# Hybrid decoder block on 8 cores: a tenth weight place, three gate/up pieces multiplied in fp32, identity products between waits, and level products over reachable columns

## The chip, the cores and the metric

The kernel runs on all 8 cores of one Trainium2 chip. Each core has TensorE (PE), VectorE (DVE), ScalarE (ACT), GpSimd (POOL) and SyncE (SP) and reads from the chip's HBM. The metric is device time in microseconds of the slowest core; the kernel before takes 269.73 us (median of 3 runs, 269.46 to 270.7). The program is the same on all cores; each computes 128 of the 1024 tokens, and no core talks to another.

## The reference

```python
a = rmsnorm(h, ln_mix);  z = a @ w_in                      # 1024 -> q,k (256 each), v,g (512 each), 16 ranks, u (512)
gk = log_sigmoid(g_lr @ w_gate_lr + b_gate) / 16           # log forget gate of each step and key channel
o = gla_chunked(q, k, v, gk)                               # S_t = diag(exp gk_t) S_{t-1} + k_t^T v_t ;  o_t = q_t S_t
o = rmsnorm(o, gla_norm) * silu(g_out)
y = multiscale_pool(u)                                     # trailing means over 2, 4, 8, 16 tokens less the token, linear map
h = h + concat(o, y) @ w_out
f = rmsnorm(h, ln_ffn)
h = h + (silu(f @ w_ffn_gate) * (f @ w_ffn_up)) @ w_ffn_down     # 1024 -> 2816 -> 1024
e = rmsnorm(h, ln_ple)
h = h + sigmoid(e @ w_ple_gate) * (p @ w_ple_proj)
out = rmsnorm(h, ln_final)
```

All data is fp32; the sequence has 1024 tokens, the model width is 1024, there are 4 heads of 64 key and 128 value channels.

## The kernel before

**Two parts for each factor.** Products go through TensorE in the type fp32r. To keep precision each fp32 factor is split into a high part, rounded by ScalarE (`*_hi`, L430 for weights), and a low part, the rest, by VectorE (`*_lo`, L648 for weights). `three` (L986) then makes three products: high times high, low times high, high times low.

**Weights** come as 49 pieces of 128 x 2048 fp32 (1 MB): q, u0, u1, g0, g1, v0, v1, o0, o1, pp, o2, o3, then of each of 11 chunks of the feed-forward part a gate/up piece for the first 512 input channels (`ga`), one for the last 512 (`gb`) and a down piece (`d`), and last pg0 to pg3. The raw piece lands in one of nine places of 16 KB a partition and is split there. SP issues nearly all DMAs from one queue in the written order; ahead of each it waits until the place is free (`freed`, L308), so a wait holds all that stands behind it. A piece's rounding and its split stand at written places of ScalarE's and VectorE's programs (`piece_high`, `piece_low`), and TensorE waits for the split (`piece_ready`, L995). The order on each engine is written by hand; waits are on semaphores.

**Stage 1, tiles.** A core needs the state of the attention that all earlier tokens leave. It goes over its own tile (s = 0) and the seven before it (s = 1 to 7). For each tile `keys(s)` makes the keys and gate ranks from the transposed tile (`xt`, two buffers, loaded by `tile_t`), VectorE scales them (`key_take`), `rank_turn` and `gates` make the gate's argument, `soften` and `gate_log` its logarithm, `suffix_sums` sums it, `decayed` weighs the keys with it, and `state_sums(s)` (TensorE, L1035) multiplies them with the token tile (`xk`, four buffers, loaded by `tile_k`) and adds up in banks 0 to 3. `tile_k(s)` for s > 4 waits for `state_sums(s-4)` (`m_done`). The own tile's attention inside 128 tokens is made by eight levels (L1103): each level is a product of decayed queries and decayed keys for a pair of heads, and VectorE copies from it the entries that a mask names (`pair_take`, L711). A level with step s concerns only queries in the upper half of each block of 2s tokens. u, g and v of the own tile are made in between (`own`), u also for a halo of tokens (UH), and the pooled part (PO, Y).

**Stage 2.** When the sums are complete (`mt_filled`), they are multiplied by v's weights into the state (`s_filled`), the output follows, then the output projection o0 to o3, and the residual.

**Stage 3, the feed-forward part.** `gate_up(c, 0)` and `gate_up(c, 1)` (L1234) make 256 gate and 256 up columns of chunk c from `ga` and `gb`; ScalarE applies silu, VectorE multiplies (`gu`), `gu_turn` transposes, ScalarE and VectorE split the result, and `down(c, n)` adds to the output. TensorE interleaves chunk c + 1's gates with chunk c's down products. Then the per-layer embedding and the last norm.

The lines around the order of the tiles in SP's queue:

```python
            piece("g1")
            piece("v1")
            tile_t(6)
            tile_k(5)
            tile_t(7)
            tile_k(6)
            tile_k(7)
            for name in PIECES[AT["o0"]:]:
```

## Time and profile before

| | |
|---|---|
| median of 3 runs | 269.73 us |
| the profiled execution | 269.85 us |
| its span, slowest core | 268.0 us |
| the other cores | 264.0 to 267.7 us |
| TensorE busy | 239.8 us (89%) |
| VectorE busy | 204.0 us (76%) |
| ScalarE busy | 172.5 us (64%) |
| moved by DMA | 64.29 MB, mean 240 GB/s |

Times in rows count from the start of the span. A row of a timeline has start, duration, engine, line, operation and the tiles; what stands in brackets is how long the engine was idle before it and what released it. A matmul with fp32 factors is recorded as two passes, one with fp32r as one. TensorE's rows overlap, so the distance between starts is what a product costs. Most products have the line of a helper (L984), as have splits of pieces; tiles tell them apart.

### The profile page before, as it was taken

How to read it: one execution, taken by the hardware profiler on the slowest of the kernel's cores; microseconds unless marked ns; L12 is line 12 of the kernel's file. 1: busy time of each engine (PE TensorE's matmuls, PEld its weight loads, DVE VectorE, ACT ScalarE, POOL GpSimd, SP SyncE). 2: the span in 40 equal slices, each digit the busy share in tenths (PEclk: the TensorE clock that was granted, in tenths of full speed). 3: DMA queues.
4: the chain of work that ended last, by engine and by line, in shares of the span. 5: the costliest groups of instructions: out<-in, count | busy, mean ns of one | idle time of the engine just before them, and what ended most of it. 6: DMA issues, size and time to landing. Idle time of an engine off the chain costs nothing.

```text
span 268.0 us, 3287 instructions; the slowest of 8 cores (264.0 to 268.0 us)
## 1 busy us (share of the span) xinstructions
PE 239.8 (89%) x1236; PEld 192.8 (72%) x1236; DVE 204.0 (76%) x275; ACT 172.5 (64%) x227; POOL 1.3 (0%) x9
## 2 busy tenths in 40 slices
PE   7978989999669979999997898799999999988960
PEld 3568578879558868999775686588888888866740
DVE  0688699977088498548876999988988899864944
ACT  3579796062596455398286696757787676657563
POOL 1000000000000000000000000000000000000000
PEclk9999995999959999999999999999999999999995
DMA  6998999349500730436899999999999999993002
GB/s 155 293 361 251 339 327 309 101 161 246 196 26 0 247 148 0 157 159 274 245 300 319 350 340 347 344 342 334 360 339 350 338 357 298 314 355 136 2 0 78
DMA packets 11906, 64.29 MB, mean 240 GB/s; under 512 B 1473, under 2 KB 2514, under 8 KB 5618
## 3 DMA queue, kind: packets, MB, share of 16 engines
q1 hardware_dynamic: 11602, 63.80, 71.7%
q10 hardware_dynamic: 288, 0.28, 0.3%
q8 instruction: 10, 0.16, 0.3%
q14 instruction: 6, 0.05, 0.1%
HBM read 63.54 MB, written 0.52 MB: 239 GB/s over the span
## 4 chain that ended last, share of the span: by engine, by line
PE 53%; DVE 24%; DMA 8%; ACT 8%; issue 4%; SPq 1%; DVEq 0%; ACTq 0%
PE pb L984 51%; DVE w_lo L648 12%; DMA xk_raw<-x_k 4%; DMA h<-x_k 4%; ACT w_hi L430 2%; DVE xt_lo L636 1%; ACT xk_sq L440 1%; PE pb L1251 1%; DVE k_lev L767 1%; DVE h L900 1%; PE pb L1225 1%; DVE h L964 1%; DVE sig L962 1%; DVE y_out L966 0%; ACT sig L598 0%
## 5 line engine op out<-in xcount | busy, mean ns | idle before, releaser
L648 DVE TENSOR_TENSOR w_lo<-w_raw,w_hi 128x2048 fp32r<-128x2048 f32 x48 | 108.8, 2286 | 8.8 <-ACT w_hi L430 8.6
L430 ACT CAST w_hi<-w_raw 128x2048 fp32r<-128x2048 f32 x48 | 90.3, 1909 | 1.2 <-DMA w_raw<-w 1.2
L984 PE MATMUL pb<-w_hi,f_hi 128*128 128x512 f32 x88 | 35.5, 403 | 1.4 <-DVE w_lo L648 1.3
L984 PE MATMUL pb<-w_lo,f_hi 128*128 128x512 f32 x88 | 34.5, 393 | 0.0
L984 PE MATMUL pb<-w_hi,f_lo 128*128 128x512 f32 x88 | 34.4, 390 | 0.0
L984 PE MATMUL pb<-wk_hi,xt_hi 128*128 128x272 f32 x64 | 21.3, 333 | 6.7 <-DVE xt_lo L636 6.7
L984 PEld LDWEIGHTS pb<-w_hi,f_hi 128*128 128x128 f32 x88 | 16.5, 188 | 5.2 <-DVE w_lo L648 1.7
L984 PEld LDWEIGHTS pb<-w_lo,f_hi 128*128 128x128 f32 x88 | 16.5, 188 | 3.7
L984 PE MATMUL pb<-wk_hi,xt_lo 128*128 128x272 f32 x64 | 19.1, 298 | 0.0
L984 PE MATMUL pb<-wk_lo,xt_hi 128*128 128x272 f32 x64 | 19.0, 298 | 0.0
L984 PE MATMUL pb<-w_hi,gu_hi 128*128 128x512 f32 x44 | 17.6, 401 | 1.5 <-DVE gu_lo L940 1.5
L984 PEld LDWEIGHTS pb<-w_hi,f_lo 128*128 128x128 f32 x88 | 16.6, 188 | 3.3
L984 PEld LDWEIGHTS pb<-wk_hi,xt_hi 128*128 128x128 f32 x64 | 12.7, 199 | 8.5 <-issue 6.5
L984 PE MATMUL pb<-w_lo,gu_hi 128*128 128x512 f32 x44 | 17.4, 396 | 0.0
L984 PE MATMUL pb<-w_hi,gu_lo 128*128 128x512 f32 x44 | 17.4, 395 | 0.0
L984 PE MATMUL pb<-kd_hi,xk_hi 128*128 128x256 f32 x56 | 16.5, 294 | 0.0
L582 ACT CAST gu_hi<-pb 128x256 fp32r<-128x256 f32 x11 | 4.1, 373 | 18.7 <-PE pb L1251 18.7
L984 PE MATMUL pb<-kd_lo,xk_hi 128*128 128x256 f32 x56 | 15.6, 279 | 0.0
L984 PE MATMUL pb<-kd_hi,xk_lo 128*128 128x256 f32 x56 | 15.6, 279 | 0.0
L475 ACT ACTIVATE log_var<-var 128x1 f32<-128x1 f32 (+2 forms) x13 | 2.6, 200 | 16.9 <-DVE var L618 16.9
L984 PE MATMUL pb<-w_hi,xg_hi 128*128 128x512 f32 (+1 forms) x32 | 12.8, 400 | 0.7 <-DVE w_lo L749 0.7
L984 PEld LDWEIGHTS pb<-wk_hi,xt_lo 128*128 128x128 f32 x64 | 12.8, 200 | 0.5 <-issue 0.2
(178 smaller groups left out, 476.5 us busy)
## 6 DMA issues: line engine op xcount, KB each, us to landing
w_raw<-w SPq DMA_DIRECT2D x49, 1024.0 KB, 10.8
xt_raw<-x_t SPq DMA_DIRECT2D x7, 512.0 KB, 7.5
xk_raw<-x_k SPq DMA_DIRECT2D x7, 512.0 KB, 8.5
wk_raw<-w_k SPq DMA_DIRECT2D x2, 544.0 KB, 8.9
xg_raw<-x_t SPq DMA_DIRECT2D x1, 512.0 KB, 5.0
h<-x_k SPq DMA_DIRECT2D x1, 512.0 KB, 10.5
c_sums<-sums SPq DMA_DIRECT2D x1, 512.0 KB, 7.8
c_masks<-masks SPq DMA_DIRECT2D x1, 512.0 KB, 7.1
```

The source lines that it names most:

```text
L430: A.copy(w_hi[s][:], w_raw[s][:]).then_inc(w_high, 1)
L440: A.activation(xk_sq[i][:], xk_raw[i][:], ACT.Square, accum_out=ss[:, s:s + 1]).then_inc(squared, 1)
L582: A.copy(gu_hi[c % 3][:], pb[6 + c % 2][:, 0:FB]).then_inc(gu_high, 1)
L636: V.tensor_tensor(xt_lo[s % 2][:], tile_raw(s), xt_hi[s % 2][:].bitcast(F32), ALU.subtract).then_inc(xt_low, 1)
L648: V.tensor_tensor(w_lo[s][:], w_raw[s][:], w_hi[s][:].bitcast(F32), ALU.subtract).then_inc(w_low, 1)
L767: V.tensor_tensor(k_lev[:, a, :].rearrange("p (l j) -> p l j", l=NL - 1), e_lev[:, a, 0:(NL - 1) * P].rearrange("p (l j) -> p l j", l=NL - 1),
L900: V.tensor_tensor(h[:, half(n)], h[:, half(n)], pb[n][:], ALU.add).then_inc(ready, 1)
L962: V.tensor_tensor(sig[:, half(n)], sig[:, half(n)], pb[2 + n][:], ALU.mult).then_inc(ple_ready, 1)
L964: V.tensor_tensor(h[:, half(n)], h[:, half(n)], sig[:, half(n)], ALU.add).then_inc(h3_ready, 1)
L984: return nc.tensor.matmul(bank, left, right, start=start, stop=stop, skip_group_check=True)
L1225: i = nc.tensor.transpose(pb[6 + n][:, k * P:(k + 1) * P], h[:, (4 * n + k) * P:(4 * n + k + 1) * P], ident)
L1251: i = nc.tensor.transpose(pb[6 + c % 2][:, k * P:(k + 1) * P], gu[c % 2][:, k * P:(k + 1) * P], ident)
```

## The change

- **Places.** The 16 KB in which the level factors lie (LEV0) become a tenth place for weights. Pieces o0, o1, pp, o2, o3 get places so that all five can land before `mt_filled`; the mixed output, `e`, `f` and squares move to other buffers.
- **gb0, gb1, gb2** are no longer split: no rounding on ScalarE, no split on VectorE; TensorE multiplies the raw piece with the unsplit `f_raw` in fp32, one product of 512 columns where there were three.
- **Identity products** of 256 columns fill TensorE's program: 3 after `keys(3)`, 3 after level round 0, 3 after round 1, 4 after round 2; and 3 products of 512 columns on zeros ahead of `keys(1)`.
- **Levels** 0 to 6 stream only the 64 reachable columns. VectorE's masked copies go over all four heads at once, 8 in all in place of 16.
- **Order.** `state_sums(1)` stands ahead of the halo product, `tile_k(5)` ahead of v1; o0 and o1 go between the last tiles; some of VectorE's and ScalarE's steps for tiles 4 to 7 swap.

```diff
+WHOLE = ('gb0', 'gb1', 'gb2')
+PARTED = {n: i for i, n in enumerate([n for n in PIECES if n not in WHOLE])}
-CYCLE = (0, 1, 2, 5, 3, 4, 6, 7, 8)
+MIX_SLOTS = (0, 1, 2, 3, 4, 0, 1, 2, 9, 5, 3, 4)
+CYCLE = (6, 7, 8, 0, 1, 2, 9, 5, 3, 4)
...
                 elif name == "g1":
-                    sp.wait_ge(pair_taken, 2 * NL)
+                    sp.wait_ge(pair_taken, NL)
+                elif s == 9:
+                    sp.wait_ge(pair_taken, NL)
...
             piece("g1")
+            tile_k(5)
             piece("v1")
             tile_t(6)
-            tile_k(5)
+            piece("o0")
             tile_t(7)
             tile_k(6)
+            piece("o1")
             tile_k(7)
-            for name in PIECES[AT["o0"]:]:
+            for name in PIECES[AT["pp"]:]:
...
-                if 2 <= s < TILES:
+                if s < 5 and s != 1:
                     tile_square(s)
-                if s < TILES:
+                if s < 5:
                     token_high(s)
                 if s >= 3:
                     suffix_exp(s - 2)
-                if 2 <= s < TILES:
+                if 2 <= s < 5:
                     root_guess(s)
                 if s >= 3:
                     decayed_high(s - 2)
                 if s == 2:
                     tile_high(s + 1)
+                if 5 <= s < TILES:
+                    tile_square(s)
+                    token_high(s)
+                    root_guess(s)
...
-            piece_high("pp")
             piece_high("o2")
+            piece_high("o3")
...
-            piece_high("o3")
+            piece_high("ga0")
...
-            for name in ("ga0", "gb0", "ga1", "gb1"):
+            for name in ('ga1',):
                 piece_high(name)
...
                 if c < CHUNKS - 2:
                     piece_high(f"ga{c + 2}")
-                    piece_high(f"gb{c + 2}")
+                    if c:
+                        piece_high(f"gb{c + 2}")
...
+                dve.wait_ge(pair_filled, 2 * f + 2)
+                heads = attn[:].rearrange("p r a i -> p (r a) i")
+                filled = two_banks[f % 2][:].rearrange("p (n l i) -> p n l i", n=HEADS, l=2)
+                for l in range(2):
+                    lev = 2 * f + l
+                    if lev:
+                        dve.wait_ge(pair_taken, lev)
+                    if lev == NL - 1:
+                        V.copy_predicated(heads, c_masks[:, lev:lev + 1, :].broadcast_to([P, HEADS, P]).bitcast(U32),
+                                          filled[:, :, l, :]).then_inc(pair_taken, 1)
+                    else:
+                        s, b = LEVELS[lev], P // (2 * LEVELS[lev])
+                        V.copy_predicated(heads.rearrange("p n (b two s) -> p n b two s", two=2, s=s)[:, :, :, 1, :],
+                                          later(c_masks[:, lev, :], lev).unsqueeze(1).broadcast_to([P, HEADS, b, s]).bitcast(U32),
+                                          filled[:, :, l, 0:P // 2].rearrange("p n (b s) -> p n b s", s=s)
                                           ).then_inc(pair_taken, 1)
...
             rank_take(4)
-            variance(5, D)
             decayed(3)
             decayed_low(3)
+            variance(5, D)
             tile_low(6)
...
             piece_low("v1")
             decayed(7)
             decayed_low(7)
+            piece_low("o0")
             scaled_take("V", v_tok[:], 0)
-            piece_low("o0")
+            piece_low("o1")
...
-            piece_low("o1")
+            piece_low("pp")
...
-            piece_low("pp")
             piece_low("o2")
+            piece_low("o3")
...
-            for name in ("o3", "ga0"):
+            for name in ("ga0",):
                 piece_low(name)
...
-            piece_low("gb0")
             variance(R_F, D)
             piece_low("ga1")
             root(R_F)
-            piece_low("gb1")
...
                     piece_low("ga2")
-                    piece_low("gb2")
...
             def piece_ready(name):
-                pe.wait_ge(w_low, AT[name] + 1)
+                if name in WHOLE:
+                    pe.wait_ge(w_landed[SLOT[AT[name]]], 16 * (TURN[AT[name]] + 1))
+                else:
+                    pe.wait_ge(w_low, PARTED[name] + 1)
...
+            def busy(name, n):
+
+                claim(name)
+                for _ in range(n):
+                    M(proj(name)[:, 0:2 * P], ident, small[:, C_ID:C_ID + 2 * P], start=True, stop=True)
+
             keys(0)
+            claim("K1")
+            for _ in range(3):
+                M(proj("K1")[:], attn[:, 0, 0, :], attn[:].rearrange("p r a i -> p (r a i)"), start=True, stop=True)
...
             keys(3, step3)
+            busy("U", 3)
             gates(2)
...
+                            to = pb[2 * (f % 2) + r][:, (a * 2 + l) * P:(a * 2 + l + 1) * P]
+                            if lev < NL - 1:
+                                i = M(to[:, 0:P // 2], k_lev[rows, a, cols], later(e_lev[rows, a, cols], lev), start=True, stop=True)
+                            else:
+                                i = M(to, qk_t[rows, PAIRS + a, :], qk_t[rows, a, :], start=True, stop=True)
                     i.then_inc(pair_filled, 1)
+                if f == 1:
+                    busy("U", 3)
+                if f == 0:
+                    busy("U", 3)
+                if f == 2:
+                    busy("UH", 4)
...
+            state_sums(1)
             claim("UH")
...
             gates(3)
-            state_sums(1)
             keys(5, step(5))
...
+                    if name in WHOLE:
+                        i = M(pb[4 + c % 2][:], f_raw[:, kt, :], w_raw[SLOT[AT[name]]][:, k * HALF:(k + 1) * HALF],
+                              start=kt == 0, stop=kt == KT - 1)
+                        continue
                     i = three(pb[4 + c % 2][:], f_hi[:, kt, :], f_lo[:, kt, :], *wide(name, k), kt == 0, kt == KT - 1)
```

## Rows read from the trace of the kernel before

**Rows 1.** Cores: span and mean granted clock of TensorE.

```profile
core 0: 268.0 us, clock 0.963
core 3: 264.2 us, clock 0.984
```

**Rows 2.** Chain that ended last, core 0: start, us, what.

```profile
64.28 6.81 DMA xk_raw<-x_k
...
85.81 4.60 DMA xk_raw<-x_k
...
98.72 18.57 PE pb L984 x102
...
128.61 4.50 DVE w_lo L648 x2
...
158.77 6.60 DVE w_lo L648 x3
...
176.59 8.30 PE pb L984 x36
```

**Rows 3.** Stretches, core 0: busy by engine, granted clock, DMA share, GB/s.

```profile
38.00:48.00 10.00, 9.85 (x49) 8.08 (x50) 9.05 (x22) 5.96 (x11) 0.00 (x0) 0.66 0.93 318
73.00:81.00 8.00, 4.68 (x20) 4.45 (x21) 5.53 (x14) 7.64 (x15) 0.00 (x0) 0.57 0.14 54
120.00:127.00 7.00, 6.85 (x56) 6.69 (x56) 6.54 (x12) 6.18 (x10) 0.00 (x0) 1.00 0.61 243
127.00:135.00 8.00, 8.00 (x37) 6.26 (x35) 6.93 (x13) 2.90 (x11) 0.00 (x0) 1.00 0.88 266
135.00:142.00 7.00, 6.72 (x30) 4.74 (x28) 5.63 (x6) 6.29 (x5) 0.00 (x0) 1.00 1.00 288
190.00:200.00 10.00, 10.00 (x46) 8.11 (x46) 8.81 (x7) 7.74 (x7) 0.00 (x0) 1.00 0.99 345
```

**Rows 4.** Timeline of SP's queue: start, us, line, transfer.

```profile
60.62 0.33 SPq L355 DMA_DIRECT2D xt_raw<-x_t  x1
64.28 0.33 SPq L362 DMA_DIRECT2D xk_raw<-x_k  x1
...
85.81 0.33 SPq L362 DMA_DIRECT2D xk_raw<-x_k  x1
```

**Rows 5.** Timelines of ScalarE, VectorE and TensorE, 68 to 99 us.

```profile
68.52 1.05 ACT L434 CAST xt_hi<-xt_raw 128x1024 fp32r<-128x1024 f32 x1 [5.98 <-DMA xt_raw<-x_t]
...
72.29 0.15 DVE L618 TENSOR_SCALAR var<-ss 128x1 f32<-128x1 f32 x1 [6.11 <-ACT xk_sq L440]
...
76.32 0.57 PE L984 MATMUL pb<-wk_hi,xt_hi 128*128 128x272 f32 x1 [4.87 <-DVE xt_lo L636]
...
98.26 0.41 DVE L688 SCALAR_TENSOR_TENSOR gk<-pb,first_row 1x256 f32<-1x256 f32 x1
```

**Rows 6.** Timeline of TensorE, fp32 products, 29 to 50 us.

```profile
29.39 3.60 PE L984 MATMUL pb<-c_sums,gk 128*128 128x512 f32 x8
38.78 4.31 PE L984 MATMUL pb<-e_lev,k_lev 64*128 64x128 f32 x32
47.61 1.82 PE L984 MATMUL pb<-e_lev,k_lev 64*128 64x128 f32 x20
50.35 0.50 PE L984 MATMUL pb<-w_hi,xg_hi 128*128 128x512 f32 x1
```

**Rows 7.** Groups by line: busy us, mean ns; idle before, releaser.

```profile
L648 DVE TENSOR_TENSOR w_lo<-w_raw,w_hi 128x2048 fp32r<-128x2048 f32 x48 | 108.8, 2286 | 8.8 <-ACT w_hi L430 8.6
L430 ACT CAST w_hi<-w_raw 128x2048 fp32r<-128x2048 f32 x48 | 90.3, 1909 | 1.2 <-DMA w_raw<-w 1.2
...
L722 DVE COPY_PREDICATED attn<-c_masks,pb 128x256 f32<-128x256 uint32 x16 | 7.1, 443 | 0.7
```

**Rows 8.** Timeline of TensorE: the first product of ga3.

```profile
173.47 0.39 PE L984 MATMUL pb<-w_hi,f_hi 128*128 128x512 f32 x1
```

**Rows 9.** Timeline of ScalarE: a weight piece late.

```profile
224.77 1.92 ACT L430 CAST w_hi<-w_raw 128x2048 fp32r<-128x2048 f32 x1 [0.49 <-DMA w_raw<-w]
```

More of the change, by code:

```diff
@@ L54 @@
 AT = {n: i for i, n in enumerate(PIECES)}
+WHOLE = ('gb0', 'gb1', 'gb2')
+PARTED = {n: i for i, n in enumerate([n for n in PIECES if n not in WHOLE])}
 PW = 2048
 FIRST_SLOTS = 5
-CYCLE = (0, 1, 2, 5, 3, 4, 6, 7, 8)
+MIX_SLOTS = (0, 1, 2, 3, 4, 0, 1, 2, 9, 5, 3, 4)
+CYCLE = (6, 7, 8, 0, 1, 2, 9, 5, 3, 4)
 SLOTS = len(CYCLE)
-SLOT = [p if p < FIRST_SLOTS else CYCLE[(p - FIRST_SLOTS) % SLOTS] for p in range(NP_)]
+SLOT = [MIX_SLOTS[p] if p < len(MIX_SLOTS) else CYCLE[(p - len(MIX_SLOTS)) % SLOTS] for p in range(NP_)]
 TURN = [SLOT[:p].count(SLOT[p]) for p in range(NP_)]
@@ L134, in build_program @@
         SMALL0 = OWN0 + 4 * KB
-        slot_at = [RING0 + 16 * KB * i for i in range(FIRST_SLOTS)] + [WK0, XK0, XK0 + 16 * KB, XT0]
+        slot_at = [RING0 + 16 * KB * i for i in range(FIRST_SLOTS)] + [WK0, XK0, XK0 + 16 * KB, XT0, LEV0]
         w_raw = [at(f"w_raw{i}", [P, PW], o) for i, o in enumerate(slot_at)]
@@ L324, in tile_raw, with later @@
             return xt_raw[s % 2][:] if s else xg_raw[:].rearrange("p k n -> p (k n)")
+        def later(cols, lev):
+            s = LEVELS[lev]
+            return cols.rearrange("p (b two s) -> p b two s", two=2, s=s)[:, :, 1, :]
         def half(n):
@@ L795, in _ @@
                     tile_low(4)
-            variance(R_HALO, D, rows=HALO2)
+                elif f == 3:
+                    variance(R_HALO, D, rows=HALO2)
             scaled_take("U", u_tok[:], 0)
             token_low(2)
+            tile_low(5)
             root(R_HALO, rows=HALO2)
@@ L807, in _ @@
             key_take(4)
-            tile_low(5)
             gate_log(3)
@@ L821, in _ @@
             rank_take(5)
-            variance(6, D)
             decayed(4)
             decayed_low(4)
+            variance(6, D)
             tile_low(7)
@@ L833, in _ @@
             rank_take(6)
-            variance(7, D)
             decayed(5)
             decayed_low(5)
+            variance(7, D)
             piece_low("g1")
@@ L1105, in _ @@
                 if f >= 2:
[L1106 removed]
+                    pe.wait_ge(pair_taken, 2 * (f - 1))
                 pe.wait_ge(lev_exp, 4)
@@ L1192, in out_part @@
                 piece_ready(piece)
+                hi, lo = (pool_hi, pool_lo) if k0 else (gla_hi, gla_lo)
                 for k in ks:
-                    i = three(pb[n][:], mix_hi[:, k0 + k, :], mix_lo[:, k0 + k, :], *wide(piece, k), k0 == 4 and k == 0,
-                              k0 == 0 and k == 3)
+                    i = three(pb[n][:], hi[:, k, :], lo[:, k, :], *wide(piece, k), k0 == 4 and k == 0, k0 == 0 and k == 3)
                 return i
```

79 lines of the change are left out of this document (34 added, 45 removed).

## The prediction

> **What bounds the kernel now.** I read the spans of the cores first, then the chain that ended last, then clock and DMA by stretches, and last each engine's timeline around the places that change. Core 0 sets the time; core 3 ends 3.8 us sooner [rows 1]. The chain [rows 2] has three kinds of place. First, two transfers of token tiles lie bare on it, 6.81 and 4.60 us. Second, from 98.7 to 127 us TensorE works with next to no gap, and from 176 us on it works in chunks of 8.30 us of products and 0.22 of transposes. Third, between these, at 128 and 158 us among others, VectorE's splitting of weight pieces (2.2 to 2.3 us each) is what TensorE waits for. TensorE falls to half its clock (1.2 of 2.4 GHz) twice on core 0: a mean of 0.66 over 38 to 48 us and of 0.57 over 73 to 81 us are 6.8 and 6.9 us at half [rows 3]. The first fall comes while it is recorded busy with level products, the second after the 4.87 us without work that the first bare transfer leaves [rows 5]. DMA carries 345 GB/s late in the kernel and 243 to 288 between 120 and 142 us.
>
> The first bare transfer is late because of order [rows 4]. `tile_k(5)` is issued at 64.28, when `state_sums(1)` has read the buffer it overwrites, and that lies behind u, the halo product and `keys(4)`. It lands 6.81 us later. ScalarE then squares and rounds it, VectorE's variance ends its 6.11 us of idleness, and only behind that variance, in VectorE's order, come `decayed(3)` and `tile_low(6)`, which `keys(6)` needs [rows 5].
>
> **The start.** Three fp32 products of 512 columns are put ahead of `keys(1)`. Such a product is recorded as two passes; c_sums has 8 passes in 3.60 us, spaced 0.43, so one product is 0.86 us [rows 6]. Three take 15.2 to 17.8. TensorE would have begun `keys(1)` at 16.79 and waited again at 18.3 to 18.9 for `kl`, so it is late by 0.4, and everything to the level factors (a serial chain of Q, transposes, gates) moves with it: +0.4.
>
> **The level stretch, 37 to 64 us.** VectorE's masked copies go from 16 of 443 ns to 7 of the same 256 elements a partition and one of 512 (an estimate of 0.7: twice the elements less the fixed part): 7.1 to 3.8 us [rows 7]. The strided rows could cost more; from -3.3 to 0 is the bound, I take -3.3, as the element count is what rows of this engine follow. VectorE's last masked copy then ends near 52.0, not 54.75.
> TensorE's level products keep their number but seven of eight levels stream 64 columns. At full clock a pass of 128 columns takes 2.74 us / 32 = 0.086, at half clock 4.24 / 32 = 0.133 [rows 6]; the part that follows the clock is so 0.047 and the rest 0.038, and 64 columns make about 0.062. The bounds are 0.043 (all of it columns) and 0.086 (none). Sixteen passes per round of the loop: 1.0 us each, 4.1 in all. Added are 3 + 3 + 3 + 4 = 13 identity products of 256 columns, 0.43 each: 5.6 us at full clock.
> TensorE's list becomes: `keys(3)` to 37.4, three products to 38.7, gates to 39.2, round 0 to 40.2, products 41.5, round 1 42.5, products 43.8, u0 (12 x 0.23) 46.6, round 2 47.6, four products 49.3, round 3 50.4, u1 53.2, `state_sums(1)` (2.95, moved here; the masked copies are done at 52.0) 56.2, halo 59.8, `keys(4)` 63.5, gates, `keys(5)` at 64.1. Before it began `keys(5)` at 64.08. So on core 0 what the clock and the shorter products give, the identity products take: 0, from -1.6 (then the masked copies at 52.0 bind) to +1.6. On the cores that never fell (core 3) it is about 1 us worse, which closes their lead over core 0.
> A rule that speaks against the shorter products: the row shows 0.086 us a pass of 128 columns, already below one full-width stream. The Trainium skill (TensorE: Matmul & The Clock Gate, "LDWEIGHTS (loading the stationary operand)") makes a weight load take its column count over 1.2 GHz, 107 ns for 128, however few columns stream behind it. By it the level products would gain nothing and the time would be 1.6 us above mine. The trace has passes closer together than that figure, so I don't hold it for a floor here.
>
> **The bare transfers, 64 to 98 us.** `tile_k(5)` is now issued right behind g1, once `state_sums(1)` ends: 56.2, landing by 62 at the latest. `tile_t(6)` waits for `keys(4)` (63.5) with v1 ahead and o0 behind it in SP's queue. Before, with two pieces ahead, it took 7.9 us [rows 4, 5]; the tiles on the chain took 4.6, nothing ahead, and 6.8 [rows 2]. I take 5.4, between these as one piece is ahead: 68.9. Then ScalarE's rounding 69.9, suffix exponent 70.3, `decayed(3)` and its split 71.7, square 72.5, variance, `tile_low(6)` 73.8. `keys(6)` starts there, not at 76.32, and at full clock. It then waits in its middle for `gate_log(4)` (75.9, 76.4), since `soften(4)` now stands behind more work on ScalarE, and ends at 78.4 where it ended at 82.1: -3.7. `tile_k(6)`, issued at 72.2, and `tile_k(7)`, at 81.9 against 85.81, are both in time. o1 stands ahead of `tile_k(7)`, but is 3 us of transfer in 9. After that VectorE is what decides: `tile_low(7)` 81.2, g0 83.4, `kl(6)` 84.4, `gate_log(5)`, `token_low(5)`, pooled 87.2, `decayed(5)` 88.8, variance(7), g1 91.9, `kl(7)` 92.9, `gate_log(6)` 93.6. Its counterpart ended at 98.26 [rows 5]. The second bare transfer and a wait of TensorE for that row shrink into this: -4.65 in all. The bounds are -2.5 (`keys(6)` starting 2.5 sooner and nothing more) and -5.5 (tiles landing in 4.6 us). The stretch to 127 us is TensorE's own work and keeps the shift: `mt_filled` 115.5, `s_filled` 122.7.
>
> **The start of the feed-forward part.** Times here are in the kernel before. The split of one out of three pieces leaves the way from `gt_low` to the residual (o3 is now split before it): the residual comes at 141.0 not 141.8, but TensorE's turn stands behind half of o3 till 141.9, so -0.65. gb0, gb1 and gb2 save 3 x 2.28 us on VectorE and 3 x 1.91 on ScalarE [rows 7] and make 12 products of three short ones (0.69) into 12 of fp32 (0.86): +2.0 on TensorE, all of it on the way. Walked through: ga0 from 145.35 to 148.1, gb0 at once to 151.6 (it started at 150.4 before), ga1 154.4, turn, gb1 158.1, down(0) 160.9, ga2 163.7, turn, gb2 167.4, down(1) 170.1, ga3 at 170.1. Before, ga3 began at 173.47 [rows 8]. VectorE is ahead of each of these by over 1 us (d1 split at 159.9, needed at 167.4), so -3.35 in all. The bounds are -1.3 (the whole of the +2.0 on top) and -6.6 (three splits gone from VectorE's path, nothing else late).
> After that it is TensorE's 8.52 us a chunk unless weights come late. A chunk is three pieces, 3.15 MB, 9.1 us at 345 GB/s: DMA is the slower, and before it had just used up its lead (ScalarE waits for a piece at 224.77) [rows 9]. The tenth place lets o3 load before `mt_filled`: 37 pieces are left at that point and not 38, which is 3.0 us, and the gaps between 120 and 142 us hold (101x7 + 78x8 + 56x7) KB, 1.7 MB or 5 us more, of which the extra place recovers some. DMA can so be 7.65 to 12.6 us early against the 8.0 that TensorE asks. It holds.
>
> **Sum.** -4.65 - 3.35 = -8.0; the +0.4 of the start is in the list of the level stretch. The span of 268.0 becomes 260.0; the profiled execution took 269.85 with 268.0 of span, and lies 0.12 over the median of 269.73. 261.8 us.
>
> **Rivals.**
> - The clock falls once more, on the slowest core. For it: a fall of 6.8 us is in the trace of core 0 twice, one of them while TensorE was recorded busy; 1.6 us without work stay ahead of `keys(6)`. Against: core 3, whose mean clock is 0.984, is free of the first one. Half of 6.8 us lost: 265.2. Chance 0.2.
> - Weights bind after all: the ring drains because o0, o1 and pp only fill gaps that cost nothing, and rates under eight equal readers stay at 243 to 288 GB/s till 142 us. Then only `mt_filled`'s shift and one piece are left, less some 1.5 us of late pieces: 263.7. Chance 0.1.
> - Better than the sum: tiles land in 4.6 us, level passes at 0.043. -0.8 and -1.2: 259.8. Chance 0.12.
> - Slower: the identity products don't hold the clock, and since they stand in TensorE's order ahead of real work, all of 38 to 60 us runs at half speed. For it: the first fall came under busy rows. Against: it ended by itself at 46.6 under u0's dense products. Twenty-two us at half speed lose 11 and outweigh 8.0: 272.8. The point from which this decides is 16 us at half speed. Chance 0.05.
> The forecast itself has the remaining 0.53. The range takes in the first three: 258.8 to 266.3. Faster by over 0.5% (1.35 us, about what can be told from no change) 0.92, within 0.03, slower 0.05.
>
> **What would show it.** The bare x_k transfers gone from the chain; `keys(6)` starting near 74; granted clock 1.00 from 38 to 80; L722 x8 and under 4 us; ga3 about 8 us sooner, and 55 us of unbroken chunks after it; ScalarE waiting for no w_raw. A half-clock stretch in the level loop, chunks over 8.6 us, or `gate_log(6)` no earlier than 96 would prove me wrong, each in its own term.

## The result, and the profile after

The changed kernel takes 266.67 us (median of 4 runs, 266.53 to 267.94); the kernel before, beside it on the same chip, 270.22 us. The ratio is 0.9882, with a 95% interval of 0.984 to 0.9924: 1.2% faster, 3.2 us by the ratio. The forecast was 261.8 us, with a range of 258.8 to 266.3, so the change did less than half of what the sum gave it, and the time lies above the range. The profiled execution took 267.94 us.

In some of the runs below a part of the cores, or in e13 all of them, had a mean granted clock of only 0.81 to 0.94, whatever the kernel; such runs are called disturbed, and figures from them are those of the other cores.

The cores first. They answer to [rows 1]; core 6 sets the time, no longer core 0.

```profile
core 0: 263.6 us, clock 0.986
...
core 3: 264.0 us, clock 0.992
...
core 6: 266.1 us, clock 0.982
```

Core 0 gained 4.4 us, core 3, which had lost no time to the clock early in the kernel before, 0.2. The chain that ended last on core 6 (start, us, what) answers to [rows 2].

```profile
36.59 28.72 PE two_banks L1010 x182
65.42 1.95 PE two_banks L1010 x14
67.39 6.26 DMA xt_raw<-x_t
...
75.95 1.06 ACT xk_sq L457 x2
77.19 1.14 DVE xt_lo L658
78.47 2.38 PE two_banks L1010 x12
```

The two bare x_k transfers are gone, as forecast. In their place stands one x_t transfer of 6.26 us that is issued only at 67.39, behind 30.8 us of TensorE's work without a gap. That is the picture of the whole miss: TensorE's own list up to `keys(4)` became longer, and behind it the transfer of tile_t(6) lies bare, which did not stand on the chain of the kernel before. Stretches of core 6 (busy by engine, granted clock, DMA share, GB/s) answer to [rows 3].

```profile
36.00:48.00 12.00, 12.00 (x79) 10.13 (x79) 11.28 (x22) 9.21 (x16) 0.00 (x0) 1.00 0.97 315
48.00:66.00 18.00, 18.00 (x116) 14.35 (x115) 9.45 (x17) 3.56 (x7) 0.00 (x0) 1.00 0.47 150
...
73.00:78.00 5.00, 3.44 (x26) 2.90 (x25) 1.87 (x4) 3.75 (x7) 0.00 (x0) 1.00 0.81 252
78.00:82.00 4.00, 3.53 (x16) 3.10 (x17) 3.65 (x10) 3.90 (x8) 0.00 (x0) 0.66 0.92 222
```

The clock is 1.00 through the level stretch, where core 0 had 0.66 [rows 3], and TensorE has no gap there. It falls once more at 78 us, after the gap that the x_t transfer leaves. Of the eight cores six have 1.00 all the way from 36 to 90 us. The other is core 5, and there it falls after 86 us, in a stretch in which TensorE is recorded 4.00 of 4.00 us busy. The groups by line answer to [rows 7].

```profile
L670 DVE TENSOR_TENSOR w_lo<-w_raw,w_hi 128x2048 fp32r<-128x2048 f32 x45 | 102.2, 2287 | 10.7 <-ACT w_hi L447 10.5
L447 ACT CAST w_hi<-w_raw 128x2048 fp32r<-128x2048 f32 x45 | 84.9, 1908 | 0.8 <-DMA w_raw<-w 0.8
...
L749 DVE COPY_PREDICATED attn<-c_masks,two_banks 128x256 f32<-128x256 uint32 x7 | 3.6, 519 | 3.1 <-PE two_banks L1010 3.0
...
L745 DVE COPY_PREDICATED attn<-c_masks,two_banks 128x512 f32<-128x512 uint32 x1 | 0.7, 734 | 0.0
```

VectorE's splits are fewer by the three pieces, and the masked copies take 4.3 us, not 7.1. Ahead of them VectorE is idle 3.0 us, waiting for TensorE: work was taken from an engine that was not the late one. The forecast's sign was "under 4 us".

Walked along the forecast's own list (us from the start of the span). The forecast's times are for core 0; core 6 sets the time of the changed kernel.

| point | forecast | core 0 | apart | core 6 | apart |
|---|---|---|---|---|---|
| `keys(3)` ends | 37.4 | 38.17 | +0.8 | 38.37 | +1.0 |
| `keys(4)` ends, tile_t(6) issued | 63.5 | 67.18 | +3.7 | 67.39 | +3.9 |
| tile_t(6) landed | 68.9 | 71.66 | +2.8 | 73.65 | +4.75 |
| `keys(6)` starts | 73.8 | 76.49 | +2.7 | 78.47 | +4.7 |
| `keys(6)` ends | 78.4 | 81.0 | +2.6 | 83.9 | +5.5 |
| `mt_filled`: last `state_sums` ends | 115.5 | 118.09 | +2.6 | 120.94 | +5.4 |
| ga3 | 165.5 | 168.35 | +2.9 | 171.19 | +5.7 |
| end of span | 260.0 | 263.6 | +3.6 | 266.1 | +6.1 |

On core 0 the error is as large when tile_t(6) is issued as at the end; the transfer then takes 4.48 us, less than forecast, and gives 0.9 back, which is lost again behind `mt_filled`. On core 6 it takes 6.26 us, and the clock falls behind it. Nearly everything was lost ahead of 85 us. From the first product with the finished sums (on core 6 at 122.27 us) to ga3 it takes 48.9 to 49.0 us where it took 52.3 to 52.4, on all eight cores.

### The profile page after: what moved, and what is told of

Its sections match the earlier page's. It is cut to its first block, busy times and chain, and to the rows that moved or that the text cites. A ratio compares the mean times of both kernels' runs of the same rounds, so it can differ in the third digit from the quotient of the medians.

```text
span 266.1 us, 3309 instructions; the slowest of 8 cores (261.5 to 266.1 us)
## 1 busy us (share of the span) xinstructions
PE 248.2 (93%) x1256; PEld 194.6 (73%) x1256; DVE 195.7 (74%) x264; ACT 167.3 (63%) x224; POOL 1.3 (0%) x9
## 4 chain that ended last, share of the span: by engine, by line
PE 70%; DVE 14%; ACT 9%; issue 3%; DMA 2%; POOLq 0%; POOL 0%; DVEq 0%; ACTq 0%
PE two_banks L1010 68%; DVE w_lo L670 6%; ACT w_hi L447 3%; DMA xt_raw<-x_t 2%; PE two_banks L1301 1%; DVE xt_lo L658 1%; ACT xk_sq L457 1%; PE two_banks L1271 1%; DVE h L990 1%; DVE kd_raw L718 1%; DVE sig L988 1%; DVE h L929 1%; DVE y_out L992 0%; ACT L559 0%; ACT L558 0%
## 5 line engine op out<-in xcount | busy, mean ns | idle before, releaser
L670 DVE TENSOR_TENSOR w_lo<-w_raw,w_hi 128x2048 fp32r<-128x2048 f32 x45 | 102.2, 2287 | 10.7 <-ACT w_hi L447 10.5
L1010 PE MATMUL two_banks<-w_hi,f_hi 128*128 128x512 f32 x76 | 30.9, 406 | 0.0
L1010 PE MATMUL two_banks<-w_hi,f_lo 128*128 128x512 f32 x76 | 30.1, 396 | 0.0
L1010 PE MATMUL two_banks<-w_lo,f_hi 128*128 128x512 f32 x76 | 29.7, 390 | 0.0
L1010 PE MATMUL two_banks<-wk_hi,xt_hi 128*128 128x272 f32 x64 | 21.4, 335 | 2.4 <-DVE xt_lo L658 2.4
L1010 PE MATMUL two_banks<-wk_lo,xt_hi 128*128 128x272 f32 x64 | 18.9, 296 | 0.0
L1010 PE MATMUL two_banks<-wk_hi,xt_lo 128*128 128x272 f32 x64 | 18.8, 294 | 0.0
L1010 PE MATMUL two_banks<-w_hi,gu_hi 128*128 128x512 f32 x44 | 18.3, 417 | 0.0
L1010 PE MATMUL two_banks<-w_lo,gu_hi 128*128 128x512 f32 x44 | 17.4, 396 | 0.0
L1010 PE MATMUL two_banks<-w_hi,gu_lo 128*128 128x512 f32 x44 | 17.4, 396 | 0.0
L1010 PE MATMUL two_banks<-kd_hi,xk_hi 128*128 128x256 f32 x56 | 16.3, 292 | 0.0
## 6 DMA issues: line engine op xcount, KB each, us to landing
w_raw<-w SPq DMA_DIRECT2D x49, 1024.0 KB, 12.4
h<-x_k SPq DMA_DIRECT2D x1, 512.0 KB, 10.3
```

Of the source, the lines that this page charges most:

```text
L670: V.tensor_tensor(w_lo[s][:], w_raw[s][:], w_hi[s][:].bitcast(F32), ALU.subtract).then_inc(w_low, 1)
L1010: return nc.tensor.matmul(bank, left, right, start=start, stop=stop, skip_group_check=True)
```

## The experiments

Theory at the outset: the level products don't get shorter with their columns, so the thirteen identity products are paid in full, and what they buy in clock is worth less. Rivals: the moved `state_sums(1)` uncovers tile_t(6); the start costs more than 0.4; the full-precision pieces give less than forecast. Each of the first eight runs takes one of these away.

### Identity products: none, and six

```diff
@@ e1_no_identity: all 13 gone   @@ e10_six_identity: the last 7 gone, the first 6 stay
             keys(3, step3)
-            busy("U", 3)                # e1 only
...
-                if f == 1:
-                    busy("U", 3)        # e1 and e10
                 if f == 0:
                     busy("U", 3)        # goes in e1, stays in e10
-                if f == 2:
-                    busy("UH", 4)       # e1 and e10
```

> The changed kernel without its 13 identity products (3 after keys(3), 3, 3 and 4 in the level loop); the three products on zeros ahead of keys(1) stay. They took 1.4 + 1.5 + 1.4 + 1.9 = 6.2 us of core 6, with TensorE unbroken from 36 to 67 us and VectorE idle in that stretch for 1.7, 1.1, 1.3 and 3.2 us. Theory A (they lie on the path, and the level stretch is TensorE's own work): the stretch to keys(5) gets 4 to 5.5 us shorter where the clock holds, and the run is 2 to 4 us faster than the changed kernel, about 263.5. Rival B (they pay for themselves, because without them the clock falls as on core 0 before): granted clock 0.5 for about 6.8 us between 38 and 50 us on several cores, 3.4 us lost there, and the run within 1 us of the changed kernel's 266.7 or slower.

Measured: 278.13 us in a disturbed run (the kernel before beside it 280.76); cores 0, 1, 4 and 5 were undisturbed, with spans of 260.5, 262.7, 260.3 and 262.2 us; the changed kernel's are 261.5 to 266.1. From the first level product to the end of the halo products they took 21.39, 21.95, 23.17 and 23.01 us; in the changed kernel it is 23.42 on every core. Three of the thirteen products stand ahead of this stretch, so it holds only ten. Stretches of core 0 (busy by engine, granted clock):

```profile
38.00:40.00 2.00, 1.03 (x6) 0.48 (x5) 1.63 (x4) 1.61 (x6) 0.00 (x0) 1.00 1.05 332
40.00:42.00 2.00, 2.00 (x26) 2.00 (x27) 1.79 (x6) 1.94 (x5) 0.00 (x0) 0.81 0.96 342
42.00:44.00 2.00, 1.54 (x11) 1.39 (x9) 2.00 (x2) 1.99 (x2) 0.00 (x0) 0.50 1.00 323
...
46.00:48.00 2.00, 2.00 (x6) 1.52 (x6) 1.97 (x3) 0.12 (x2) 0.00 (x0) 0.50 1.05 349
48.00:50.00 2.00, 2.00 (x21) 1.59 (x20) 0.82 (x1) 0.00 (x0) 0.00 (x0) 0.98 0.80 311
```

Without them the clock does fall, 7 us at 0.50 on cores 0, 1 and 4 and 10 us on core 5, and yet the stretch is shorter: the products cost more than the fall that they prevent. The clock was still falling while TensorE was recorded 2.00 of 2.00 busy, behind a stretch in which it was 1.03 busy.

The stretch is not shorter by the ten products' 4.7 us, and not only for the clock. Without them TensorE comes earlier to the first product of u0 and waits there for VectorE's split, 0.46 us on core 0 and most on core 4. In the kernel before, a core at full clock waited there too (first row e1, core 4; second row before, core 3):

```profile
43.95 0.77 PE L1010 MATMUL two_banks<-w_hi,xg_hi 128*128 128x512 f32 x1 [2.70 <-DVE w_lo L670]
```

```profile
43.04 0.47 PE L984 MATMUL pb<-w_hi,xg_hi 128*128 128x512 f32 x1 [1.19 <-DVE w_lo L648]
```

So a fall of the clock need not cost half of its length. In the kernel before, the way from the first level product to the end of the halo products took 18.3 to 18.5 us on the four cores whose clock fell for 6.8 us in it, and 17.8 to 18.4 on the four where it stayed at 1.00: 0.4 us more on the mean.

> The changed kernel without the identity products after rounds 1 and 2 (7 of 13); those after keys(3) and after round 0 stay. Without any, TensorE was at half clock for 7 to 8 us between 40 and 50 us on every core looked at, and the stretch from the first level product to the end of the halo products took 21.4 to 23.2 us against 23.41. Theory A (six are enough for the clock): granted 1.00, that stretch 20.3 to 20.8 us, the run 2 to 3 us faster than the changed kernel. Rival B (all are needed): a fall of about 7 us on most cores, the stretch 22 to 23.5 us, the run within 1 us.

Measured: 262.98 us (262.1 to 263.83), ratio to before 0.975 [0.9715, 0.9785], 3.7 us under the changed kernel. The stretch takes 20.0 to 20.1 us instead of 23.42, and the clock stays up on core 0:

```profile
38.00:48.00 10.00, 10.00 (x75) 8.00 (x74) 9.06 (x18) 6.07 (x11) 0.00 (x0) 1.00 0.95 308
48.00:58.00 10.00, 9.79 (x64) 7.39 (x62) 7.14 (x13) 3.44 (x6) 0.00 (x0) 1.00 0.58 150
```

On all eight cores it is 1.00 in the level stretch. Six products hold it here; the other seven only lengthen TensorE's list. (`state_sums(1)` now comes so early that it waits for the last masked copy, as the forecast's lower bound had it: on core 0 it starts 0.4 us late.)

```profile
52.34 0.35 PE L1010 MATMUL two_banks<-kd_hi,xk_hi 128*128 128x256 f32 x1 [0.21 <-DVE attn L745]
```

### Level products over all columns again

```diff
-                                i = M(to[:, 0:P // 2], k_lev[rows, a, cols], later(e_lev[rows, a, cols], lev), start=True, stop=True)
+                                i = M(to, k_lev[rows, a, cols], e_lev[rows, a, cols], start=True, stop=True)
```

> The changed kernel with level products that stream all 128 columns again; VectorE's 8 masked copies still read the reachable half. Sixteen passes took 1.53 us for 64 columns at full clock in the changed kernel and 1.37 for 128 columns in the kernel before. Theory A (a pass has a floor of about 0.09 us, whether 64 or 128 columns stream behind the weight load): rounds of 1.5 to 1.7 us, the run within 0.6 us of the changed kernel. Rival B (my term in the prediction: half the columns take off 0.024 us a pass): each round 0.4 us longer, 1.5 us in all, the run 1 to 1.5 us slower.

Measured: 266.37 and 267.74 us in the two undisturbed runs; the same stretch 23.78 us on all cores, against 23.42. Doubling the columns of seven of the eight levels costs 0.36 us. (VectorE's masked copies in this run read the reachable half out of the full width, and are as many.) TensorE's timeline, the full width (core 0) first, then the changed kernel (core 6):

```profile
39.14 1.71 PE L1010 MATMUL two_banks<-e_lev,k_lev 64*128 64x128 f32 x16
40.78 1.56 PE L1010 MATMUL two_banks<-small 128*128 128x256 f32 x6
```

```profile
40.39 1.60 PE L1010 MATMUL two_banks<-e_lev,k_lev 64*128 64x64 f32 x16
41.92 1.56 PE L1010 MATMUL two_banks<-small 128*128 128x256 f32 x6
43.41 1.60 PE L1010 MATMUL two_banks<-e_lev,k_lev 64*128 64x64 f32 x16
44.94 1.56 PE L1010 MATMUL two_banks<-small 128*128 128x256 f32 x6
```

A round of 16 passes takes 1.64 us from its start to the next group's at 128 columns and 1.53 at 64, so 0.102 and 0.096 a pass: half the columns save 0.007 us. The forecast took 0.062 a pass, 1.0 a round. It read 0.086 out of two rounds that stood side by side; core 3 before has one pair and one that is followed by other work:

```profile
39.03 2.82 PE L984 MATMUL pb<-e_lev,k_lev 64*128 64x128 f32 x32
...
45.94 1.71 PE L984 MATMUL pb<-e_lev,k_lev 64*128 64x128 f32 x16
```

Thirty-two passes are recorded in 2.82 us, sixteen in 1.71. A round costs more by itself than behind another, and the identity products part all four.

### No products on zeros at the start

```diff
             claim("K1")
-            for _ in range(3):
-                M(proj("K1")[:], attn[:, 0, 0, :], attn[:].rearrange("p r a i -> p (r a i)"), start=True, stop=True)
```

> The changed kernel without the three products of 512 columns on zeros ahead of keys(1). On core 6 they run from 16.2 to 18.4 us and keys(1) starts right behind. Theory A: they cost 0.4 to 1.0 us of a serial chain, so the run is 0.4 to 1.0 us faster. Rival B: they keep the clock for the stretch after them; without them a fall of 6 to 7 us comes somewhere before 60 us on some core, and the slowest core gains nothing or loses up to 3 us.

Measured: 265.47 to 266.65 us in the three undisturbed runs, against 266.67 for the changed kernel. From the first `keys(0)` product to the first query product it takes 8.85 to 12.08 us (mean of the eight cores 9.9); the changed kernel has 10.6 on seven cores and 11.59 on core 4 (mean 10.7), the kernel before 8.4 to 10.3 (mean 9.6). So the products cost 0.8 to 1.1 us on the mean core, not 0.4, and without them the clock is still 1.00 on all eight cores through the level stretch.

### The three pieces, split again and by themselves

```diff
@@ e4_all_split (from the changed kernel)
-WHOLE = ('gb0', 'gb1', 'gb2')
+WHOLE = ()
@@ e8_whole_alone (from the kernel before)
+WHOLE = ('gb0', 'gb1', 'gb2')
+                    if name in WHOLE:
+                        i = M(pb[4 + c % 2][:], f_raw[:, kt, :], w_raw[...][:, k * HALF:(k + 1) * HALF], ...)
+                        continue
```

> The changed kernel with gb0, gb1 and gb2 split and multiplied in three products again, at the places where the kernel before has their rounding and splitting. Theory A (my term for the start of the feed-forward part, -3.35 with o3's order, of which the three pieces make about 2.7): ga3's first product comes about 2.7 us later after the first f product (24.75 us on core 0 in the changed kernel, 27.4 before), and the run takes about 269.4. Rival B (the tenth place and the earlier weights would have sped this part anyway): under 1 us slower than the changed kernel.

Measured: disturbed throughout (284.44 us); on cores 2 and 3, which were not, the way from the first product of the feed-forward part to ga3 is 27.44 and 27.43 us. It is 24.75 in the changed kernel and 27.43 before. The three unsplit pieces give 2.68 us. The other 0.72, from 24.9 to 24.18 between the first product with the finished sums and that product, stay without them. The forecast gave them to the order of o3's split; no run takes that order alone.

> The kernel before with one part of the change: gb0, gb1 and gb2 unsplit, multiplied in fp32 (f_lo moved off f_raw for it). Theory A (this is where the change's whole gain comes from): from the first f product to ga3's takes 24.8 us in place of 27.4, the run is 2.5 to 3 us faster than the kernel before, so the remaining parts of the change together bring 0 to 1 us. Rival B (without the tenth place the weights bind, since before they were just in time at 224.77 us): ScalarE waits for w_raw by 2 to 3 us in all late in the chunks, and the run is under 1.5 us faster.

Measured: 269.8 us, ratio 0.9964 [0.9933, 0.9995]. The 2.7 us appear where they should (24.74 us to ga3 on core 0) and are lost again: from ga3 to the end it takes 97.7 us on core 0 (94.9 to 97.7 by core) where the kernel before has 94.5 on every core and the changed one 95.3 on its core 0. ScalarE's list of waits on core 0 says for what, here this kernel and then the one before (us in total, times, longest):

```profile
ACT w_hi L432 <- DMA w_raw<-w: 6.4, 7, 1.8
```

```profile
ACT w_hi L430 <- DMA w_raw<-w: 1.2, 3, 0.5
```

Without the rest of the change TensorE and VectorE run ahead of the weights. The gain of this step is real only with the rest: that was the forecast's rival of weights that bind after all. The tenth place is the part that was meant to keep it away, and that it does so is argued and not shown, as it was not run by itself.

### Where state_sums(1) and the tiles stand

```diff
@@ e7_old_order (from the changed kernel)
-            tile_k(5)
             piece("v1")
             tile_t(6)
-            piece("o0")
+            tile_k(5)
             tile_t(7)
             tile_k(6)
-            piece("o1")
             tile_k(7)
...
-            state_sums(1)
             claim("UH")
...
             gates(3)
+            state_sums(1)
             keys(5, step(5))
```

> The changed kernel with state_sums(1) behind gates(3) and tile_k(5), v1, o0, o1 in SP's old order. Theory A (my term: the early tile_k(5) takes a bare transfer out, and what is bare in the changed kernel is tile_t(6), behind v1 and with o0 behind it): tile_k(5) is issued near 68 us and lands near 74, keys(6) starts at 78 or 79 in place of 76.4 (core 0) to 78.5 (core 6), and the run is 1 to 3 us slower than the changed kernel. Rival B (the one bare tile took the other's place, so the move brought nothing): within 0.7 us.

Measured: 264.19 us, ratio 0.9775 [0.9739, 0.981], 2.5 us under the changed kernel. The clock is 1.00 on all eight cores from 36 to 90 us, and the spans lie within 1.4 us of each other. From the second to the third `state_sums` it takes 7.2 to 7.8 us; in the changed kernel 8.1 to 11.1 by core. ScalarE's timeline shows the transfer, in e7 (core 3) and in the changed kernel (core 6):

```profile
67.50 1.05 ACT L449 CAST xt_hi<-xt_raw 128x1024 fp32r<-128x1024 f32 x1 [2.30 <-DMA xt_raw<-x_t]
...
70.25 1.05 ACT L455 ACTIVATE xk_sq<-xk_raw 128x1024 f32<-128x1024 f32 x1
```

```profile
73.66 1.05 ACT L451 CAST xt_hi<-xt_raw 128x1024 fp32r<-128x1024 f32 x1 [4.36 <-DMA xt_raw<-x_t]
```

tile_t(6) can be issued only when `keys(4)` has read its buffer, and `keys(6)` needs it behind `keys(5)`. With `state_sums(1)` between these two, TensorE has 2.9 us more to do meanwhile. Moved ahead of the halo product, that cover stands where no transfer needed it: TensorE then has `keys(5)` and one `state_sums` left, and waits.

```profile
70.22 0.27 PE L1047 MATMUL two_banks<-small,kl 128*17 128x128 f32 x1 [0.54 <-DVE gk L702]
...
78.47 0.36 PE L1010 MATMUL two_banks<-wk_hi,xt_hi 128*128 128x272 f32 x1 [2.03 <-DVE xt_lo L658]
```

(The changed kernel, core 6.) The first of these rows shows a second thing that `state_sums(1)` covered. It used to stand between `gates(3)` and `keys(5)`, while ScalarE and VectorE made `gate_log(3)`, which the middle of `keys(5)` needs. Without it `keys(5)` takes 4.7 us on every core, where it takes 3.6 in e7 and in the kernel before. On core 0 this 1.15 us is the largest single part of the 2.8 us by which its third `state_sums` starts later than in e7.

How long tile_t(6) takes is not a matter of its neighbours in the queue alone: in the changed kernel, with v1 ahead and o0 behind on every core, it takes 4.1 to 6.3 us by core, and core 6 has the longest.

And tile_k(5), issued at 66.94 in e7 and so later than before the change [rows 4], is not waited for: the square at 70.25 has no idle time before it. On the other cores it is the same but for core 7, where ScalarE waits 0.51 us.

> e7 (264.2 us) put two things back at once: state_sums(1) behind gates(3), and SyncE's order of v1, o0, o1 and tile_k(5). This kernel, the changed one (266.7 us) with state_sums(1) alone put back, tells which of them counts; SyncE's order stays the new one. Theory: the place of state_sums(1) is what counts, since it lies on TensorE between keys(4), which releases tile_t(6), and keys(6), which needs it; its 3.0 us of products cover the landing again, keys(6) waits for under 0.5 us, from the second to the third state_sums 7.2 to 8.0 us on all cores, and 264.0 to 264.9 us in all. Rival: SyncE's order counts, because o0 and o1 now stand ahead of tile_k(7) and tile_k(6) and share the DMA engines with tile_t(6); then keys(6) or the square of tile 6 still waits for 1 to 3 us, and the time is 265.5 to 266.7 us.

This was meant to tell the two parts of e7 apart, `state_sums(1)` put back and SyncE's order left new. Measured: 283.9 us with all cores at a mean clock of 0.91 to 0.94, against 275.46 for the kernel before in the same state (ratio 1.0302 [1.0234, 1.0371]). So it is slower than the kernel before, where theory and rival both had it 3 to 6 us faster. Up to 70 us all eight cores have the clock at 1.00, so what comes there can be read. From the second to the third `state_sums` it takes 15.4 us (cores 4 and 7) to 18.0 (core 3). SyncE's queue on core 7, and the wait of TensorE behind it:

```profile
67.16 0.33 SPq L377 DMA_DIRECT2D xk_raw<-x_k  x1
67.53 0.43 SPq L365 DMA_DIRECT2D w_raw<-w  x1
68.01 0.43 SPq L370 DMA_DIRECT2D xt_raw<-x_t  x1
68.48 0.43 SPq L365 DMA_DIRECT2D w_raw<-w  x1
...
80.88 0.56 PE L1010 MATMUL two_banks<-wk_hi,xt_hi 128*128 128x272 f32 x1 [6.54 <-DVE xt_lo L658]
```

tile_k(5) waits for `state_sums(1)` and holds v1 and tile_t(6) behind it in the queue. All four go out from 67.2 on, and tile_t(6) lands 8 us later (7.9 to 9.9 by core). SyncE's new order needs the early `state_sums(1)`, and the early `state_sums(1)` costs the cover. The fourth combination, the early `state_sums(1)` with SyncE's old order, was not run, so how the 2.5 us of e7 divide between the two is open.

```diff
@@ e6_tiles_first (from the changed kernel)
             tile_k(5)
-            piece("v1")
             tile_t(6)
+            piece("v1")
+            tile_t(7)
             piece("o0")
-            tile_t(7)
             tile_k(6)
```

> The changed kernel with tile_t(6) ahead of v1 and tile_t(7) ahead of o0 in SP's queue. tile_t(6) took 4.5 us (core 0) to 6.3 us (core 6) from issue to landing, and the second product stretch to the third differs between the cores by just this: 8.3 to 11.1 us. Theory A (the two pieces around it hold the tile back): it lands in 3.4 to 4 us, keys(6) starts within 1 us on all cores, the slowest core gains 1.5 to 2.5 us, the run takes about 264.8. Rival B (the transfer's time is contention of all cores, not the queue's neighbours; or VectorE and ScalarE bind right behind): under 0.7 us.

Measured: 269.0 us in the one undisturbed run, slower than the changed kernel where 264.8 was expected. On the undisturbed cores of the profiled run tile_t(6) takes 3.3 to 5.4 us and the first wait shrinks (7.3 to 9.5 us between the second and the third `state_sums`, against 8.1 to 11.1), and the next grows, from 10.2 to between 12.4 and 15.7: now tile_k(6), with o0 ahead and o1 behind it, takes 5.3 to 7.5 us, and the square of tile 6 is late, by 1.95 us on core 3. The wait moved, it didn't go.

### The order of squares and variances

```diff
@@ e9_old_order_all (from e7_old_order; ScalarE, then VectorE)
-                if 5 <= s < TILES:
-                    tile_square(s)
-                    token_high(s)
-                    root_guess(s)
...
+            variance(5, D)
             decayed(3)
             decayed_low(3)
-            variance(5, D)
```

(The first part returns to its place ahead of the suffix exponent; the second is done for tiles 6 and 7 as well.)

> The run before it (e7) put SyncE's order and the place of state_sums(1) back as they were before the change and took 264.2 us, 2.5 us less than the changed kernel. This kernel puts back one thing more: ScalarE's and VectorE's old order of the squares and variances of tiles 5 to 7. Theory: the new order of those two engines is what hides the landings of tile_k(5) and tile_k(6), and the old one leaves keys(6) waiting as in the kernel before: from the second to the third state_sums 11 to 14 us instead of 7.2 to 7.6, the granted clock low again somewhere between 74 and 82 us, and 267 to 269 us in all. Rival: the new order is worth nothing once SyncE's order is the old one, and the time stays within 0.7 us of 264.2 us, with 7.2 to 7.6 us between the two state_sums.

Measured: 267.76 us (267.64 to 267.89), ratio 0.9919 [0.9899, 0.994]. That is 3.6 us more than e7, with the same queue. From the second to the third `state_sums`: 9.3 and 9.7 us on cores 0 and 5, 10.9 on cores 1 and 3. ScalarE's and TensorE's timelines on core 1, and two pieces of the chain that ended last there (start, us, what):

```profile
69.26 1.05 ACT L449 CAST xt_hi<-xt_raw 128x1024 fp32r<-128x1024 f32 x1 [3.40 <-DMA xt_raw<-x_t]
71.47 1.06 ACT L455 ACTIVATE xk_sq<-xk_raw 128x1024 f32<-128x1024 f32 x1 [1.16 <-DMA xk_raw<-x_k]
...
73.61 0.37 ACT L477 ACTIVATE suf_exp<-two_banks 128x256 f32<-128x256 f32 x1
...
76.68 0.36 PE L1004 MATMUL two_banks<-wk_hi,xt_hi 128*128 128x272 f32 x1 [1.91 <-DVE xt_lo L652]
```

```profile
67.59 3.85 DMA xk_raw<-x_k
...
85.72 4.76 DMA xk_raw<-x_k
```

The suffix exponent, on which TensorE's next products hang, stands behind a square that waits for tile_k(5), and comes at 73.6; in e7 it is at 69.0 (core 3). Both x_k transfers are bare on the chain again, as in [rows 2]. So what took them off the path was this swap on two engines (which of the two counts was not separated), not the earlier issue of tile_k(5) to which the forecast gave it.

### Put together

```diff
@@ e12_old_order_six: e7_old_order and the 7 identity products gone as in e10
@@ e11_best: e12 and the 3 products on zeros gone as in e2
```

> e7's kernel with 6 identity products in the level stretch instead of 13 (those behind rounds 1 and 2 are gone; those behind the first stay). With the changed kernel's own order this edit took 3.3 us from the stretch and 3.7 us from the time (262.98 against 266.67 us). Theory: the two edits add up, since they act on different stretches: 264.2 less 3.3 is 260.9 us, with tile_t(6) released 3.3 us sooner as well, so that nothing new waits for it. Rival: in the old order v1, o0 and tile_t(6) follow keys(4) closer together, the transfers run into each other sooner, and keys(6) waits for 1 to 3 us again: 262 to 264 us.

Measured: 259.66 us (259.15 to 260.25), ratio 0.962 [0.9593, 0.9647], 1.2 us under the sum of the two edits. The stretch from the first level product to the end of the halo products is 16.76 us, where e7 has 20.53: 3.8 us less, where e10 had 3.3 to 3.4 less. As in e10, two of the four rounds now stand side by side again, and these 32 passes take 2.59 us to the next product, not twice 1.53; other than in e10, no `state_sums(1)` waits there for the masked copies.

> e12's kernel without the three fp32 products on zeros ahead of keys(1). In the changed kernel they made the way from keys(0) to the first query product about 1.0 us longer. Theory: all of it comes back, 1.0 us below e12's time, 259.9 us by the sum. Rival: keys(1) then waits for its own tile's high parts and the clock is half for longer at the start, so that it comes out within 0.4 us of e12.

Measured: 258.61 us (258.27 to 259.77), ratio to before 0.9595 [0.9562, 0.9628]; 1.05 us under e12, as the theory had it. It is 8.1 us faster than the changed kernel (on another chip; by the two ratios 7.8). All spans of the profiled run lie between 255.3 and 256.4 us.

## Why the prediction missed

**The start, +0.4: mis-sized.** It is 0.8 to 1.1 on the mean core (e2), and 1.05 in time from e12 to e11. The forecast read it off core 0, where the way to the first query product was already 10.27 us and grew to 10.61, as forecast; other cores had taken as little as 8.4, and with the products seven of the eight take 10.6.

**The level stretch, 0: the step that failed.** On core 0 `keys(5)` starts at 67.70 us, not 64.1. The term held 4.1 us of level passes and 5.6 of identity products. The passes take 6.2: 0.096 each, at which the width hardly counts, where the forecast took 0.062, between 0.043 and 0.086. Of these 2.1 us some 1.5 are the width (0.086 less 0.062, over 64 passes) and 0.6 the rounds standing alone (0.096 less 0.086); both are estimates from these rows. The identity products take 6.0. The bound of 0.086 was no bound: it was read from passes that follow one another, and in the new list none do for longer than one round. The split into a part that follows the clock and a rest was misread as well. The 4.24 us of "half clock" hold 1.0 us at full clock, before core 0 fell (kernel before, core 0):

```profile
38.78:39.80 1.02, 1.02 (x13) 1.02 (x13) 0.71 (x4) 0.96 (x4) 0.00 (x0) 0.98 0.95 365
39.80:43.02 3.22, 3.22 (x25) 3.00 (x22) 3.16 (x4) 3.11 (x3) 0.00 (x0) 0.50 0.99 324
```

With that put right the part that follows the clock comes out larger than 0.047, and the forecast would have been further off: a pass that gets longer at half clock does not get shorter with its columns. The error of +3.9 at `keys(4)` on core 6 is so 1.0 that is there when `keys(3)` ends (with it, that core 6 began `keys(0)` at 12.77 us and core 0 of the forecast at 11.77), 2.1 from the passes, 0.4 from the identity products and 0.4 from smaller things. The forecast had weighed one rule against the shorter products and set it aside. The Trainium skill (TensorE: Matmul & The Clock Gate, "LDWEIGHTS (loading the stationary operand)") gives the time of a weight load by the columns of the weights alone, an estimate of 107 ns for 128. That figure is above the trace still (0.096 us, and 0.081 in a train), but the trace agrees in that the streamed width hardly counts: 128 columns to 64 brought 0.007 us a pass. The forecast set the rule aside for its figure; for the width it would have served.

**The clock in that stretch: right, with the wrong price.** It is held on all cores. What that gives, it gives only where the clock had fallen (cores 0, 4, 5, 6), and in the kernel before the fall had cost those cores only 0.4 us on the mean against the others from the first level product to the end of the halo products, as the others waited for VectorE's splits there. On cores 1, 2, 3 and 7 the clock was at 1.00 already, and the identity products bought none. The forecast said this of core 3 ("about 1 us worse"). It was 3.8 us at the start of `keys(5)`, 63.92 to 67.74.

**The bare transfers, -4.65: right in kind, with the wrong cause, and half of it spent.** x_k left the chain, by the swap on ScalarE and VectorE (e9). But the forecast priced tile_k(5)'s move as a gain, and the move of `state_sums(1)` that makes it possible as nothing. The two together cost 2.5 us (e7): `state_sums(1)` no longer covers `gate_log(3)`, 1.15 us in `keys(5)` on every core, nor tile_t(6). The list of the prediction has `keys(5)` run through. The transfer itself took 6.26 us on core 6 where 5.4 was taken (4.1 to 5.3 on the others), and `keys(6)` 5.3 us there instead of 4.6, at half clock (0.66 over 78 to 82 us) after that wait; on cores at full clock it took 4.4 to 4.5. Of the -4.65, read at the first product with the finished sums, core 0 has -1.72 and core 6, against itself (120.81 to 122.27), +1.46.

**The start of the feed-forward part, -3.35: right.** It is -0.72 and -2.68, so -3.4, on all eight cores; from ga0 to ga3 it takes 24.75 us, as in the walked list. That the 0.7 comes from o3's order was not tested.

**The weights: right.** ScalarE waits 0.8 us for weights on core 6 in all, 3.8 on core 0, and ga3 to the end is 94.8 to 95.3 us (before 94.5). e8 shows what is spared: up to 3.2 us, by core.

**The rivals.** The nearest was "the clock falls once more", 265.2: it does, on the core that sets the time, but it is worth some 0.9 us here (`keys(6)` 5.3 us against 4.4 to 4.5) and not 3.4; the rest of the way to 266.67 is the level passes and the cover. No rival held both. Of the signs named beforehand five read against the forecast: `keys(6)` at 78.47 and not near 74, a clock of 0.66 from 78 to 82 us, the masked copies at 4.3 us and not under 4, ga3 2.3 us sooner than on core 0 before and not 8, and `gate_log(6)`'s last row at 99.10, after the 96 that was to prove it wrong.

## What to carry to other kernels

Price a short product by the distance between starts of products in the same surroundings: a train's mean does not hold for a train cut in pieces, and fewer columns behind the same weight load may bring next to nothing. A stretch at half clock need not cost half of its length: look at how long the cores at full clock waited there. Before moving work up on the engine that sets the pace, ask what transfer and what chain on the other engines it was covering, and which wait in the in-order queue hangs on it. Filler that holds the clock has a price on every core, so halve it until the clock falls; here 6 products of 13 did the same for 3.7 us less.

## What the runs showed of the hardware

- TensorE at half clock for some 7 us with level products (e1) gave a shorter stretch than at full clock with ten identity products in it (21.4 us against 23.42 on core 0). It dropped from 1.00 while recorded fully busy, behind a stretch with 1.03 of 2.00 us busy. In the kernel before, 6.8 us at half clock went with a stretch that was longer by 0.4 us on the mean.
- A pass of 64 columns with a weight load of its own (fp32 passes, 64 rows) took 0.096 us and one of 128 columns 0.102, in rounds of 16; in trains of 32 it is 0.081 (e12, a quarter of the passes with 128 columns) and 0.086 (before, 128).
- A 512 KB tile with the same neighbours in the queue, one 1 MB piece ahead and one right behind, took 4.1 to 6.3 us by core; behind a tile and a piece issued at once it landed 7.9 to 9.9 us after its issue (e13).
